# Three placement edits in an eight-core encoder layer: the PSUM turn of gate and up products, the bank of the masked scores, and the order of the last down blocks

## The chip, the cores and the metric

The kernel runs on the 8 cores of one Trainium2 chip. Each core takes one prompt stream of 8192 frames and two short sample streams of 32 frames, with its own copy of every weight; no core talks to another. The time is that of the slowest core, in device microseconds. The engines are called PE (TensorE; PEld is its weight load), DVE (VectorE), ACT (ScalarE), POOL (GpSimd) and SP (SyncE, which here issues DMAs).

## What is computed

One encoder layer, with RMSNorms before and after each sub-layer. Cut from the reference:

```python
h = rmsnorm(x, g_pre_mix)
z = h @ w_in                                  # (.., 2560): u | q | f | i | g
y_pool = pool_mix(u_ext, n_valid, w_pool, pool_scale)    # windows of 2, 4, 8, 16 frames
...
b = jnp.cumsum(logf, axis=2)                  # HGRN2, chunk by chunk
attn = jnp.einsum('bhtk,bhsk,bhtsk->bhts', q, k, decay)
o = jnp.einsum('bhts,bhsv->bhtv', attn, v) + jnp.einsum('bhtk,bhkv->bhtv', q * jnp.exp(b), S0)
S1 = jnp.exp(b_last[:, :, 0, :])[..., None] * S0 + jnp.einsum('bhsk,bhsv->bhkv', k_dec, v)
...
y_mix = jnp.concatenate([y_pool, y_hg], axis=-1) @ w_out
x = x + rmsnorm(y_mix, g_post_mix)
h2 = rmsnorm(x, g_pre_ffn)
f = (jax.nn.silu(h2 @ w_gate) * (h2 @ w_up)) @ w_down    # D_FF = 2816
x = x + rmsnorm(f, g_post_ffn)
```

Outputs are the frames of both groups and the last pooling rows and states.

## The kernel before

**Tiles.** The prompt stream is cut into 16 tiles of 512 frames, t = 1 to 16, and tile 0 is the 64 sample frames. A tile has four sub-tiles j of 128 frames, and a sub-tile four chunks of 32 frames, each of which moves the HGRN state on by one step.

**Stages.** Three tiles are in work at once. In period p, `plan_a(p)` runs the gate and up products of tile p (22 blocks of 128 channels, G and U for each, 8 matmuls of 512 columns per product; 44 in all, in the text called groups of 1.73 us) and puts the mixing of tile p+1 between them, one piece behind each G or U. `plan_b(p)` then runs the out projection F of tile p+1 (sub-tile by sub-tile, two halves of 512 columns), and the down products D of tile p in six weight blocks (nh, b): nh is the half of the output columns, b the part of the 2816 channels (8, 8 and 6 blocks of 128). Each block runs over the four sub-tiles, and the input projection W of tile p+2 stands between the D of blocks 2 to 6, eight matmuls behind each. In periods 15 and 16 there is no W.

**The order** is one list of items, written out by these planners, and each engine walks it and emits what is its own. An engine is a strict queue: a wait holds everything behind it. Waits are on counting semaphores; `Mono` leaves out a wait that an earlier one of the same engine already covers.

**Mixing a tile** (t of 3 and up, `sub_pieces`), per sub-tile j, with G or U products of the other tile between the pieces: P (key by value, one bank for each of four chunks, 4 to 7), S 0 and the pool product E, S 1, then OY(j-1), a piece later A (the scores of 128 by 128 frames for four heads, one bank) and S 2, two pieces later O (masked scores by values, bank 3) and S 3, then Q (query by state, added to O's bank) and OS. On DVE, A is the masking into `attm` (L1199), S is a subtraction off P's bank and a product with the decay (L1218, L1221), and OY writes `yhg` (L1235) and so empties O's bank.

**Banks.** PSUM has eight, and `put` gives each product one and remembers who held it before; `take` on PE waits for the eviction of that one. G, U and (from tile 3 on) E go round banks 0, 1, 2 by a counter that runs through all tiles. F uses banks 0 and 1 for even sub-tiles and 2 and 3 for odd ones, D sub-tile j uses bank j, W banks 4 and 7, O bank 3, and A bank 3 too in these tiles. Tile 1 has 88 products in the turn (with tile 0's), tiles 2 to 15 have 44 and four E, tile 16 has 44. In the kernel before, the last U of tiles 2 to 15 falls on bank 0. The eviction of G is a SiLU on ACT into `sgate` (L1107), that of U a product on DVE into `hT` (L1271).

A of sub-tile 0 waits for the keys (`gb_nk`), the queries (`gq_mul`) and the eviction of bank 3 by the down blocks; A of the others for `oy_done` alone.

**The end of a tile.** Behind the last D of a sub-tile come DQ (the sum of squares on ACT, L1115; on DVE the sum into `stat`, L1290, and the eviction into `fb1`, L1295) and DX (the power on POOL, L1393; two updates of the frames on DVE, L1304 and L1305; the store of the sub-tile by a DMA that POOL issues, L1400). `fb1` is one buffer, so DQ of the next sub-tile waits on DVE for DX of this one, and POOL holds the next power behind its wait for DX and the store.

**Weights** stream through a ring of four slots of 1 MB, loaded by SP (L1436) as soon as the block four before is used up.

Of the kernel before, what the change touches and what calls it, by code (L numbers as in the profile page):

```python
# [77 lines left out]
def quad(t):  # L78

    return t >= 3  # L80


def pair_of(t, k):
# [140 lines left out]
def plan_b(p, NT):  # L224
    t1, t2 = p + 1, p + 2
    main = []
    side = {}
    if t1 <= NT:
        for j in range(4):
            main += [("F", t1, j, 0), ("F", t1, j, 1)]  # L230
        if by_dma(("TL", t1)):
            side.setdefault(3, []).append(("TLM", t1, 3))
        for j in range(4):
            side.setdefault(2 * j + 1, []).append(("FQ", t1, j))
            side.setdefault(2 * j + 3, []).append(("FR", t1, j))
            side.setdefault(2 * j + 5, []).append(("N2S", t1, j))
            if by_dma(("N2T", t1, j)):
                side.setdefault(3 * j + 7, []).append(("N2C", t1, j))
                side.setdefault(3 * j + 8, []).append(("N2T", t1, j))
                side.setdefault(3 * j + 14, []).append(("N2M", t1, j))  # L240
            else:
                side.setdefault(2 * j + 7, []).append(("N2C", t1, j))
                side.setdefault(2 * j + 9, []).append(("N2T", t1, j))
    withw = t2 <= NT
    order_w = [None, "q", "f", "v", "u", "g"]
    for k, (nh, b) in enumerate(((0, 0), (0, 1), (0, 2), (1, 0), (1, 1), (1, 2))):
        wb = order_w[k] if withw else None
        wu = w_units(t2, wb) if wb else []
        if p == 1:
            main.append(("D", 0, nh, b, 0))  # L250
            if b == 2:
                side.setdefault(len(main) - 1, []).append(("DQ", 0, nh, 0))
                if nh == 1:
                    side.setdefault(len(main), []).append(("DX", 0, 0))
        for j in range(4):
            main.append(("D", p, nh, b, j))
            if b == 2:
                side.setdefault(len(main) - 1, []).append(("DQ", p, nh, j))
            if wu:
                main.append(wu[j])  # L260
            if b == 2 and nh == 1:
                side.setdefault(len(main) - 1, []).append(("DX", p, j))
            if wb == "f":
                at = len(main) - 1 + 2 * j
                side.setdefault(at, []).extend([("GA", t2, j), ("GM", t2, j)])
                side.setdefault(at + 2, []).append(("GB", t2, j))
                if by_dma(("NK", t2)):
                    side.setdefault(at + 2, []).append(("NK", t2, j))
    if withw and t2 == NT:
        side.setdefault(len(main), []).append(("UO", t2))  # L270
    return merge(main, side)
# [80 lines left out]
def build_program(NT=NT_FULL):  # L352
# [128 lines left out]
    for it in items:  # L481
        k = it[0]
        if k == "W":
            put(rotation["W"] % early if it[1] < 3 else (4, 7)[rotation["W"] % 2], it)
            rotation["W"] += 1
        elif k in ("G", "U"):
            put(rotation["GU"] % 3, it)
            rotation["GU"] += 1
        elif k == "O":
            put(2 if it[1] == 0 else 3, it)  # L490
            early = 2 if it[1] == 0 else early
        elif k == "OY" and it[1] == 0:
            early = 3
        elif k == "P":
            for c in pair_of(it[1], it[3]):
                put(4 + c if quad(it[1]) else (4, 6, 7)[rotation["P"] % 3], (k, it[1], it[2], c))
                rotation["P"] += 1
        elif k == "E" and quad(it[1]):
            put(rotation["GU"] % 3, it)
            rotation["GU"] += 1  # L500
        elif k in ("A", "E") or (k in ("NK", "TL", "N1T") and not by_dma(it)):
            put(4 + it[2] if k == "N1T" and it[1] == 2 else 3 if k == "A" and quad(it[1]) else 5, it)
        elif k == "N2T" and not by_dma(it):
            put(5 if it[1] == 2 else 5 + it[2] % 2, it)
        elif k == "F":
            put(2 * f_pair(it[1], it[2]) + it[3], it)
        elif k == "D" and it[3] == 0:
            put(6 if it[1] == 0 else it[4], (k, it[1], it[2], it[4]))
        elif k == "WPT":
            put(0, it)  # L510
        elif k == "WF":
            for g in range(4):
                put(rotation["W"] % 3, (k, it[1], g))
                rotation["W"] += 1
# [793 lines left out]
    def gpsimd_program(h):  # L1308
# [12 lines left out]
        for it in items:  # L1321
# [54 lines left out]
            elif k == "GM":  # L1376
# [5 lines left out]
                if t == 2:  # L1382
# [3 lines left out]
                h.tensor_tensor(qf_of(t)[:, hd, 0:T], src[:, hd, 0:T], E1[:, 0:T], ALU.mult).then_inc(S["gq_mul"], 1)  # L1386
                h.tensor_copy(dec_of(t)[:, hd, 0:T // CH],
                              E1[:, 0:T].rearrange("p (c t) -> p c t", t=CH)[:, :, CH - 1]).then_inc(S["gq_dec"], 1)
            elif k == "DX":
                t, j = it[1], it[2]  # L1390
                P = pt(t)
                q.wait_ge(S["d_ss"], no(*it))
                h.tensor_tensor(stat_of(t)[0:P, 60 + j:61 + j], stat_of(t)[0:P, 56 + j:57 + j], mhalf[0:P, 0:1], ALU.pow).then_inc(  # L1393
                    S["d_rstd"], 1)
                q.wait_ge(S["d_x"], no(*it))
                if t == 0:
                    h.dma_start(out=ys_d, in_=xs_sb[:, :]).then_inc(S["st_ys"], 16)
# [178 lines left out]
```

## Time and profile before

| | us |
|---|---|
| median of 3 runs | 2925.92 (2924.97 to 2925.97) |
| the profiled execution | 2926.74 |
| its span, slowest core (core 2) | 2925.2 |
| spans of the other cores | 2919.0 to 2922.1 |
| PE busy | 2797.4 (96%) |
| DVE busy | 1579.9 (54%) |
| ACT busy | 1145.2 (39%) |
| POOL busy | 434.0 (15%) |

The rows below are read from core 2. A row of the timeline is a run of instructions of one line: its start from the span's start, its length, and in brackets how long the engine sat idle before it and what ended that. On PE the length of a row holds the pipeline of its last matmul too, so rows of a stream overlap; the chain of work that ended last has each one only up to the start of the next. "issue" before a weight load only means that no semaphore explains the gap in loads.

### The profile page before, as it was taken

Reading aid. Unit: us, or ns where it says so; the run is one execution under the profiler, and the core shown is the slowest. Engines: PE = TensorE matmul, PEld = TensorE weight load, DVE = VectorE, ACT = ScalarE, POOL = GpSimd, SP = SyncE. Lnnn points to the kernel's source line nnn. Section 1 sums busy time; section 2 is a strip of 40 time slices with the busy share of each in tenths; the row PEclk is TensorE's granted clock in tenths of the full one; section 3 lists DMA queues with packets and bytes.
Section 4 is the critical chain, followed back from the end, with each engine's and each line's share of the span. In section 5 each row is a group of like instructions: output and inputs, shape, how many; then the busy total and the mean of one; then the engine's idle time right before and its main releaser. Section 6 shows DMA issues by size and latency. Waiting matters only on the chain.

```text
span 2925.2 us, 47208 instructions; the slowest of 8 cores (2919.0 to 2925.2 us)
## 1 busy us (share of the span) xinstructions
PE 2797.4 (96%) x15856; PEld 1285.9 (44%) x15856; DVE 1579.9 (54%) x2143; ACT 1145.2 (39%) x2450; POOL 434.0 (15%) x740
## 2 busy tenths in 40 slices
PE   5868999999999999999999999999999999999997
PEld 2324444444444444444444444444444444444443
DVE  4454455555655555565556556555655655555422
ACT  5444324344352434435253443524344252433311
POOL 2121110111111011111101111110111111010100
PEclk9879999999999999999999999999999999999999
DMA  8348876566656656665565656566566656655552
GB/s 208 66 101 204 222 204 208 161 211 168 222 162 187 205 163 208 172 221 160 188 201 160 216 173 221 158 186 204 162 216 173 221 155 187 204 160 191 159 183 98
DMA packets 258247, 531.60 MB, mean 182 GB/s; under 512 B 188141, under 2 KB 188589, under 8 KB 211034
## 3 DMA queue, kind: packets, MB, share of 16 engines
q1 hardware_dynamic: 244314, 469.47, 52.1%
q0 software_dynamic: 13696, 59.10, 7.9%
q8 instruction: 133, 2.18, 0.3%
q14 instruction: 104, 0.85, 0.1%
HBM read 450.41 MB, written 59.34 MB: 174 GB/s over the span
## 4 chain that ended last, share of the span: by engine, by line
PE 89%; DVE 5%; issue 3%; ACT 1%; DMA 1%; POOL 0%; DVEq 0%; SPq 0%; ACTq 0%; POOLq 0%
PE psum L919 39%; PE psum L933 20%; PE psum L798 11%; PE psum L908 8%; PE psum L792 8%; DVE fb L1189 1%; DVE S L1218 1%; PE psum L845 1%; PE psum L862 1%; PE psum L887 1%; DMA xb<-x 1%; DVE yhg L1235 1%; DVE hT L1271 1%; DMA ring<-win_s 0%; PE psum L820 0%
## 5 line engine op out<-in xcount | busy, mean ns | idle before, releaser
L919 PE MATMUL psum<-actF,ring 128*128 128x512 bf16 x5632 | 1273.4, 380 | 15.5 <-DVE hT L1271 6.2
L919 PEld LDWEIGHTS psum<-actF,ring 128*128 128x128 bf16 x5632 | 528.9, 98 | 626.2 <-issue 31.9
L933 PE MATMUL psum<-ring,hT 128*128 128x512 bf16 x2816 | 654.3, 379 | 0.0
L1271 DVE TENSOR_TENSOR hT<-sgate,psum 128x512 bf16<-128x512 bf16 x352 | 241.7, 687 | 524.1 <-PE psum L919 444.3
L933 PEld LDWEIGHTS psum<-ring,hT 128*128 128x128 bf16 x2816 | 275.0, 98 | 332.2 <-issue 2.1
L798 PE MATMUL psum<-ring,actT 128*128 128x512 bf16 x1440 | 341.1, 381 | 1.6 <-DMA ring<-win_s 1.6
L1107 ACT ACTIVATE sgate<-psum 128x512 bf16<-128x512 f32 x374 | 212.8, 569 | 317.0 <-PE psum L919 316.8
L1053 ACT ACTIVATE Sbf<-S 128x512 bf16<-128x512 f32 x248 | 155.9, 629 | 443.1 <-DVE S L1221 401.1
L1313 POOL TENSOR_SCALAR stat<-stat 128x1 f32<-128x1 f32 (+2 forms) x218 | 57.7, 265 | 1322.2 <-ACT junk L1061 719.4
L908 PE MATMUL psum<-ring,yT 128*128 128x512 bf16 x1024 | 226.8, 382 | 17.7 <-DVE hT L1271 14.2
L792 PE MATMUL psum<-actT,ring 128*128 128x512 bf16 x960 | 228.6, 383 | 1.5 <-DVE actT L1154 1.5
L798 PEld LDWEIGHTS psum<-ring,actT 128*128 128x128 bf16 x1440 | 141.0, 98 | 172.6 <-issue 5.2
L1189 DVE RECIPROCAL fb<-tE 128x512 f32<-128x512 f32 x56 | 187.4, 3347 | 4.8 <-DVE tE L1178 4.8
L1315 POOL TENSOR_TENSOR stat<-stat,cst 128x1 f32<-128x1 f32 (+2 forms) x218 | 184.2, 845 | 34.3 <-POOL stat L1313 3.1
L1221 DVE TENSOR_TENSOR S<-S,dec 128x512 f32<-128x512 f32 x248 | 171.7, 692 | 26.6 <-DVE S L1218 0.9
L1218 DVE TENSOR_TENSOR S<-S,psum 128x512 f32<-128x512 f32 x240 | 163.6, 682 | 30.3 <-ACT Sbf L1053 29.7
L908 PEld LDWEIGHTS psum<-ring,yT 128*128 128x128 bf16 x1024 | 99.6, 98 | 143.4 <-issue 28.5
L1249 DVE TENSOR_TENSOR fb<-psum,gpm_bc 128x1024 f32<-128x1024 f32 (+1 forms) x65 | 79.6, 1225 | 132.0 <-ACT junk L1082 132.0
L792 PEld LDWEIGHTS psum<-actT,ring 128*128 128x128 bf16 x960 | 94.5, 99 | 116.6 <-issue 5.5
L1143 DVE TENSOR_TENSOR actF<-actF,cst 128x1024 bf16<-128x1024 bf16 x56 | 77.6, 1393 | 123.3 <-DMA actF<-xn 123.2
L1386 POOL TENSOR_TENSOR qf<-qf,tE 128x512 bf16<-128x512 bf16 x56 | 65.0, 1162 | 519.8 <-DVE tE L1178 519.8
L1115 ACT ACTIVATE junk<-psum 128x512 bf16<-128x512 f32 (+1 forms) x130 | 77.6, 597 | 132.7 <-PE psum L933 132.6
(174 smaller groups left out, 2135.4 us busy)
## 6 DMA issues: line engine op xcount, KB each, us to landing
ring<-wgu_s SPq DMA_DIRECT2D x165, 1024.0 KB, 5.6
ring<-win_s SPq DMA_DIRECT2D x70, 1024.0 KB, 6.7
ring<-wdn_s SPq DMA_DIRECT2D x60, 1024.0 KB, 5.0
xb<-x SPq DMA_DIRECT2D x64, 512.0 KB, 7.3
y<-xb POOLq DMA_DIRECT2D x64, 512.0 KB, 5.9
ring<-wout_s SPq DMA_DIRECT2D x30, 1024.0 KB, 6.6
ring<-wdn_s SPq DMA_DIRECT2D x30, 768.0 KB, 5.4
ring<-w_gu POOLq DMA_DIRECT2D x11, 1024.0 KB, 13.2
```

The source lines that it names most:

```text
L792: ins = h.matmul(bank(it)[:, 0:T], sv[:, kc, i * 128:(i + 1) * 128], aT[:, kc, 0:T], start=(kc == 0), stop=(kc == 7))
L798: ins = h.matmul(bank(it)[0:P, :], aT[:, kc, i * 128:i * 128 + P], sv[:, kc, :], start=(kc == 0), stop=(kc == 7))
L908: ins = h.matmul(bank(it)[0:P, :], yT_of(t)[:, kc, j * 128:j * 128 + P], sv[:, kc, :], start=(kc == 0), stop=(kc == 7))
L919: ins = h.matmul(bank(it)[:, 0:T], sv[:, 0 if k == "G" else 1, kc, lo:lo + 128], actF_of(t)[:, kc, 0:T], start=(kc == 0), stop=(kc == 7))
L933: ins = h.matmul(bank(key)[0:P, :], hT_of(t)[:, fc, j * 128:j * 128 + P], sv[:, f, :], start=(fc == 0), stop=(fc == NFC - 1))
L1053: h.activation(Sbf[g % 4][:, :, :], S_out(t, j, c), AF.Copy).then_inc(S["s_bf"], 1)
L1107: h.activation(sgate[:, g % 2, 0:T], bank(it)[:, 0:T], AF.Silu).then_inc(S["g_evac"], 1)
L1189: h.reciprocal(tE2[:, 0:T], E1[:, 0:T]).then_inc(S["gb_rec"], 1)
L1218: h.tensor_tensor(So, Si, bank(("P", t, j, c)).rearrange("p (h v) -> p h v", h=4), ALU.subtract).then_inc(S["s_sub"], 1)
L1221: h.tensor_tensor(So, So, dec_of(t)[:, :, cg:cg + 1].to_broadcast([128, 4, 128]), ALU.mult).then_inc(S["s_mul"], 1)
L1271: h.tensor_tensor(hT_of(t)[:, fc, 0:T], sgate[:, g % 2, 0:T], bank(it)[:, 0:T], ALU.mult).then_inc(S["u_hm"], 1)
L1315: h.tensor_tensor(stat_of(t)[0:P, out:out + n], stat_of(t)[0:P, e:e + n], mhalf[0:P, 0:n], ALU.pow).then_inc(osem, 1)
```

## The change

Three edits.

1. `gate_bank` sets the counter of the turn at the first G of each tile of 1 and up, so that the tile's last product lands on bank 2. For tile 1 the first G moves from bank 0 to bank 2, for tiles 2 to 15 from bank 1 to bank 0, and tile 16 starts on bank 1 as it did.
2. A of tiles 3 and up goes to bank 4, the bank of chunk 0's P, in place of bank 3, O's bank.
3. In period 16 the down products of the last two weight blocks, (1, 1) and (1, 2), run sub-tile by sub-tile, 8 matmuls of the one and 6 of the other, with the sub-tile's DQ and DX behind them. For that, POOL's power moves from the item DX to DQ of the second half, for all tiles.

```diff
@@ -78,6 +78,12 @@
 def quad(t):
 
     return t >= 3
+
+
+def gate_bank(t, NT):
+
+    n = 2 * NFC * (2 if t == 1 else 1) + (4 if t < NT and quad(t + 1) else 0)
+    return (2 - (n - 1)) % 3
 
 
 def pair_of(t, k):
@@ -246,6 +252,8 @@
     for k, (nh, b) in enumerate(((0, 0), (0, 1), (0, 2), (1, 0), (1, 1), (1, 2))):
         wb = order_w[k] if withw else None
         wu = w_units(t2, wb) if wb else []
+        if p == NT and nh == 1 and b > 0:
+            continue
         if p == 1:
             main.append(("D", 0, nh, b, 0))
             if b == 2:
@@ -266,6 +274,10 @@
                 side.setdefault(at + 2, []).append(("GB", t2, j))
                 if by_dma(("NK", t2)):
                     side.setdefault(at + 2, []).append(("NK", t2, j))
+    if p == NT:
+        for j in range(4):
+            main += [("D", p, 1, 1, j), ("D", p, 1, 2, j)]
+            side.setdefault(len(main) - 1, []).extend([("DQ", p, 1, j), ("DX", p, j)])
     if withw and t2 == NT:
         side.setdefault(len(main), []).append(("UO", t2))
     return merge(main, side)
@@ -484,6 +496,8 @@
             put(rotation["W"] % early if it[1] < 3 else (4, 7)[rotation["W"] % 2], it)
             rotation["W"] += 1
         elif k in ("G", "U"):
+            if k == "G" and it[2] == 0 and it[1] > 0:
+                rotation["GU"] = gate_bank(it[1], NT)
             put(rotation["GU"] % 3, it)
             rotation["GU"] += 1
         elif k == "O":
@@ -499,7 +513,7 @@
             put(rotation["GU"] % 3, it)
             rotation["GU"] += 1
         elif k in ("A", "E") or (k in ("NK", "TL", "N1T") and not by_dma(it)):
-            put(4 + it[2] if k == "N1T" and it[1] == 2 else 3 if k == "A" and quad(it[1]) else 5, it)
+            put(4 + it[2] if k == "N1T" and it[1] == 2 else 4 if k == "A" and quad(it[1]) else 5, it)
         elif k == "N2T" and not by_dma(it):
             put(5 if it[1] == 2 else 5 + it[2] % 2, it)
         elif k == "F":
@@ -1386,12 +1400,14 @@
                 h.tensor_tensor(qf_of(t)[:, hd, 0:T], src[:, hd, 0:T], E1[:, 0:T], ALU.mult).then_inc(S["gq_mul"], 1)
                 h.tensor_copy(dec_of(t)[:, hd, 0:T // CH],
                               E1[:, 0:T].rearrange("p (c t) -> p c t", t=CH)[:, :, CH - 1]).then_inc(S["gq_dec"], 1)
-            elif k == "DX":
-                t, j = it[1], it[2]
-                P = pt(t)
-                q.wait_ge(S["d_ss"], no(*it))
+            elif k == "DQ" and it[2] == 1:
+                t, j = it[1], it[3]
+                P = pt(t)
+                q.wait_ge(S["d_ss"], no("DX", t, j))
                 h.tensor_tensor(stat_of(t)[0:P, 60 + j:61 + j], stat_of(t)[0:P, 56 + j:57 + j], mhalf[0:P, 0:1], ALU.pow).then_inc(
                     S["d_rstd"], 1)
+            elif k == "DX":
+                t, j = it[1], it[2]
                 q.wait_ge(S["d_x"], no(*it))
                 if t == 0:
                     h.dma_start(out=ys_d, in_=xs_sb[:, :]).then_inc(S["st_ys"], 16)
```

**The boundary on PE.** The end of tile 2's gate and up products (L919, `actF` by `ring`) and the start of tile 3's out projection (L908, `yT` by `ring`), before:

```order
L919 MATMUL psum<-actF,ring1 128x512 [waits u_hm]
L919 MATMUL psum<-actF,ring1 128x512 x7
L919 MATMUL psum<-actF,ring1 128x512 [waits g_evac]
L919 MATMUL psum<-actF,ring1 128x512 x7
L908 MATMUL psum<-ring2,yT 128x512 [waits tl_evac,ld_ring2,u_hm]
L908 MATMUL psum<-ring2,yT 128x512 x7
L908 MATMUL psum<-ring3,yT 128x512 [waits ld_ring3]
L908 MATMUL psum<-ring3,yT 128x512 x7
L908 MATMUL psum<-ring2,yT 128x512 [waits tl_evac,g_evac]
L908 MATMUL psum<-ring2,yT 128x512 x7
L908 MATMUL psum<-ring3,yT 128x512 [waits oy_done]
```

The same place in the change, where these lines have become L933 and L922:

```order
L933 MATMUL psum<-actF,ring1 128x512 [waits u_hm]
L933 MATMUL psum<-actF,ring1 128x512 x7
L933 MATMUL psum<-actF,ring1 128x512 [waits g_evac]
L933 MATMUL psum<-actF,ring1 128x512 x7
L922 MATMUL psum<-ring2,yT 128x512 [waits tl_evac,ld_ring2,u_hm]
L922 MATMUL psum<-ring2,yT 128x512 x7
L922 MATMUL psum<-ring3,yT 128x512 [waits ld_ring3,g_evac]
L922 MATMUL psum<-ring3,yT 128x512 x7
L922 MATMUL psum<-ring2,yT 128x512 [waits tl_evac,u_hm]
L922 MATMUL psum<-ring2,yT 128x512 x7
L922 MATMUL psum<-ring3,yT 128x512 [waits oy_done]
```

The products stand in the same order; `u_hm` of the first F is now an earlier count (the U before the last), and the waits for the last G and the last U stand one and two products of F later.

**The scores on PE.** Sub-tile 1 of tile 3 beside tile 2's products: A is L845 and O is L873, before:

```order
L919 MATMUL psum<-actF,ring2 128x512 [waits ld_ring2,g_evac]
L919 MATMUL psum<-actF,ring2 128x512 x7
L919 MATMUL psum<-actF,ring2 128x512 [waits e_evac]
L919 MATMUL psum<-actF,ring2 128x512 x7
L845 MATMUL psum<-qf,nkT 128x128 [waits oy_done]
L845 MATMUL psum<-qf,nkT 128x128 x3
L919 MATMUL psum<-actF,ring2 128x512 [waits u_hm]
L919 MATMUL psum<-actF,ring2 128x512 x7
L919 MATMUL psum<-actF,ring2 128x512 [waits g_evac]
L919 MATMUL psum<-actF,ring2 128x512 x7
L873 MATMUL psum<-v_bf,attm 128x128 [waits a_evac]
L873 MATMUL psum<-v_bf,attm 128x128 x3
```

In the change, where they are L859 and L887:

```order
L933 MATMUL psum<-actF,ring2 128x512 [waits ld_ring2,g_evac]
L933 MATMUL psum<-actF,ring2 128x512 x7
L933 MATMUL psum<-actF,ring2 128x512 [waits e_evac]
L933 MATMUL psum<-actF,ring2 128x512 x7
L859 MATMUL psum<-qf,nkT 128x128 [waits s_sub]
L859 MATMUL psum<-qf,nkT 128x128 x3
L933 MATMUL psum<-actF,ring2 128x512 [waits u_hm]
L933 MATMUL psum<-actF,ring2 128x512 x7
L933 MATMUL psum<-actF,ring2 128x512 [waits g_evac]
L933 MATMUL psum<-actF,ring2 128x512 x7
L887 MATMUL psum<-v_bf,attm 128x128 [waits a_evac,oy_done]
L887 MATMUL psum<-v_bf,attm 128x128 x3
```

A waits for the state's subtraction (`s_sub`) in place of OY, and O waits for OY as well as for the masked scores.

**The last down blocks on PE.** Tile 16, weight blocks in `ring1` and `ring2`, before:

```order
L933 MATMUL psum<-ring0,hT 128x512 [waits d_evac]
L933 MATMUL psum<-ring0,hT 128x512 x7
L933 MATMUL psum<-ring1,hT 128x512 [waits ld_ring1]
L933 MATMUL psum<-ring1,hT 128x512 x31
L933 MATMUL psum<-ring2,hT 128x512 [waits ld_ring2]
L933 MATMUL psum<-ring2,hT 128x512 x23
L1493 UNCONDITIONAL_BRANCH
```

In the change (L947 is the down product):

```order
L947 MATMUL psum<-ring0,hT 128x512 [waits d_evac]
L947 MATMUL psum<-ring0,hT 128x512 x7
L947 MATMUL psum<-ring1,hT 128x512 [waits ld_ring1]
L947 MATMUL psum<-ring1,hT 128x512 x7
L947 MATMUL psum<-ring2,hT 128x512 [waits ld_ring2]
L947 MATMUL psum<-ring2,hT 128x512 x5
L947 MATMUL psum<-ring1,hT 128x512 x8
L947 MATMUL psum<-ring2,hT 128x512 x6
L947 MATMUL psum<-ring1,hT 128x512 x8
L947 MATMUL psum<-ring2,hT 128x512 x6
L947 MATMUL psum<-ring1,hT 128x512 x8
L947 MATMUL psum<-ring2,hT 128x512 x6
```

The same 56 products, now alternating between the two slots. On DVE, ACT, POOL and SP the instructions and their waits stand in the same order in both kernels. Beyond what is shown, E and O of sub-tile 0 wait for an eviction of the down products (`d_evac`) in the change, and the first U of tile 1 for one more eviction of F.

## Rows read from the trace of the kernel before

**Rows 1.** Stretches: us; busy PE, PEld, DVE, ACT, POOL; PEclk, DMA, GB/s

```profile
603.00:774.00 171.00, 169.74 (x947) 77.48 (x944) 97.69 (x131) 69.10 (x146) 25.74 (x42) 1.00 0.61 188
...
2868.00:2906.00 38.00, 38.00 (x178) 17.25 (x176) 5.67 (x10) 4.81 (x14) 0.56 (x1) 1.00 0.24 84
```

**Rows 2.** Waits, whole trace: engine, line waited for, total us, times, longest us

```profile
PEld psum L845 <- issue: 27.4, 46, 1.8
...
PE psum L908 <- DVE hT L1271: 14.2, 14, 1.0
...
PE psum L845 <- DVE yhg L1235: 3.8, 14, 0.6
```

**Rows 3.** Timeline behind tile 5: start, us, engine, line, [idle before, releaser]

```profile
1019.77 7.07 PE L919 MATMUL psum<-actF,ring 128*128 128x512 bf16 x32
...
1023.57 0.69 DVE L1271 TENSOR_TENSOR hT<-sgate,psum 128x512 bf16<-128x512 bf16 x1 [1.63 <-PE psum L919]
...
1027.02 0.69 DVE L1271 TENSOR_TENSOR hT<-sgate,psum 128x512 bf16<-128x512 bf16 x1 [1.63 <-PE psum L919]
...
1027.85 13.97 PE L908 MATMUL psum<-ring,yT 128*128 128x512 bf16 x64 [1.01 <-DVE hT L1271]
```

**Rows 4.** Chain that ended last, beside tile 5: start us, us, what

```profile
943.46 1.73 PE psum L919 x8
...
952.86 0.22 PE psum L845 x4
...
970.05 0.37 PE psum L845 x4
...
1005.00 0.37 PE psum L845 x4
```

**Rows 5.** Timeline, from tile 4's last down block into tile 5

```profile
939.79 0.68 DVE L1295 TENSOR_TENSOR fb<-psum,gpf_bc 128x512 f32<-128x512 f32 x1
...
943.30 1.89 PE L919 MATMUL psum<-actF,ring 128*128 128x512 bf16 x8
```

**Rows 6.** Timeline beside tile 5: the scores A of tile 6

```profile
952.48 0.43 PEld L845 LDWEIGHTS psum<-qf,nkT 128*128 128x128 bf16 x4
...
968.77 1.12 DVE L1235 SCALAR_TENSOR_TENSOR yhg<-psum,stat,sgg 128x128 bf16<-128x128 f32 x4
...
970.01 0.24 PEld L845 LDWEIGHTS psum<-qf,nkT 128*128 128x128 bf16 x4 [0.45 <-issue]
...
982.67 0.68 DVE L1218 TENSOR_TENSOR S<-S,psum 128x512 f32<-128x512 f32 x1
...
986.38 1.12 DVE L1235 SCALAR_TENSOR_TENSOR yhg<-psum,stat,sgg 128x128 bf16<-128x128 f32 x4
...
987.65 0.38 PE L845 MATMUL psum<-qf,nkT 128*128 128x128 bf16 x4 [0.25 <-DVE yhg L1235]
...
988.21 0.69 DVE L1199 TENSOR_TENSOR attm<-psum,cst 128x512 bf16<-128x512 f32 x1
...
991.11 0.42 PEld L873 LDWEIGHTS psum<-v_bf,attm 128*128 128x128 bf16 x4
```

**Rows 7.** Timeline, last sub-tile of tile 4 (squares, store)

```profile
941.88 0.60 ACT L1115 ACTIVATE junk<-psum 128x512 bf16<-128x512 f32 x1 [0.70 <-PE psum L933]
...
946.68 0.57 POOL L1400 DMA_DIRECT2D y<-xb  x1 [2.15 <-DVE xb L1305]
```

**Rows 8.** Timeline, tail of tile 16

```profile
2903.86 0.56 POOL L1393 TENSOR_TENSOR stat<-stat,cst 128x1 f32<-128x1 f32 x1 [104.26 <-DVE stat L1290]
...
2906.58 0.60 ACT L1115 ACTIVATE junk<-psum 128x512 bf16<-128x512 f32 x1 [0.61 <-PE psum L933]
...
2907.16 0.57 POOL L1393 TENSOR_TENSOR stat<-stat,cst 128x1 f32<-128x1 f32 x1
...
2916.48 0.57 POOL L1400 DMA_DIRECT2D y<-xb  x1 [2.15 <-DVE xb L1305]
```

**Rows 9.** Timeline of SP's queue in the last tile

```profile
2875.43 7.23 SPq L1436 DMA_DIRECT2D ring<-wdn_s  x2
```

More of the change, by code:

```diff
@@ L1388, in gpsimd_program @@
                               E1[:, 0:T].rearrange("p (c t) -> p c t", t=CH)[:, :, CH - 1]).then_inc(S["gq_dec"], 1)
+            elif k == "DQ" and it[2] == 1:
+                t, j = it[1], it[3]
+                P = pt(t)
+                q.wait_ge(S["d_ss"], no("DX", t, j))
+                h.tensor_tensor(stat_of(t)[0:P, 60 + j:61 + j], stat_of(t)[0:P, 56 + j:57 + j], mhalf[0:P, 0:1], ALU.pow).then_inc(
+                    S["d_rstd"], 1)
             elif k == "DX":
                 t, j = it[1], it[2]
-                P = pt(t)
-                q.wait_ge(S["d_ss"], no(*it))
-                h.tensor_tensor(stat_of(t)[0:P, 60 + j:61 + j], stat_of(t)[0:P, 56 + j:57 + j], mhalf[0:P, 0:1], ALU.pow).then_inc(
-                    S["d_rstd"], 1)
                 q.wait_ge(S["d_x"], no(*it))
```

## The prediction

> **What bounds the kernel now.** I read the views in this order: the stretches, the waits of TensorE (PE), the timeline at each wait, and the last microseconds. In a period of the steady part TensorE is busy 169.74 of 171.00 us, at a granted clock of 1.00; so it is at 38.00 of 38.00 us in the last products, without a pause in them [rows 1]. TensorE sets the time there, and the kernel can only become faster where TensorE pauses or after its last product. The waits name the pauses: 14 of 1.0 us before L908 (the out projection) until an hT product of L1271 is done, and 14 that sum to 3.8 us before L845 (the scores A) until yhg of L1235 is done [rows 2]; the others lie in the start and at the head of tile 16, which the change leaves as they are. After the last product there is a tail of some 19 us, which I take up below.
>
> **Part 1, the turn of the gate and up banks.** Before, the last U product of tiles 2 to 15 lands on bank 0, and the first out projection F(t1,0,0) needs bank 0. TensorE ends L919 at 1019.77 + 7.07 = 1026.84, the DVE product of that U runs from 1027.02 to 1027.71, and L908 starts at 1027.85 [rows 3]: 1.01 us of idle time. What is late is start to start, though. A 512-column product in a stream starts 0.216 us after the one before it (1.73 us for 8 of them in the chain) [rows 4], and its own row is 0.379 long (1.89 us for 8: 7 x 0.216 + 0.379) [rows 5]. The last L919 product thus started at 1026.46, the next product could have started at 1026.68, and it started 1.17 us later.
>
> The Trainium skill (TensorE: Matmul & The Clock Gate, Part 2, steps 4 and 5) says why these differ: the drain of a product overlaps the fill of the next only in a stream, so a pause exposes it. By the idle column alone this part would be 14 x 1.01 = 14.1 us; by the starts, which the rows above bear out, it is more.
>
> After, bank 0 holds the U before the last, whose DVE product ended at 1023.57 + 0.69 = 1024.26 [rows 3], 2.4 us before it is wanted; bank 1 holds the last G, wanted one group of 1.73 us later; and bank 2 holds the last U, wanted two groups of 1.73 us after its end, when its DVE product took 0.9. Nothing of the boundary is late then. The evictions behind F follow F's own ends, so they move along with it. Sum: 14 x 1.17 = **16.4 us**. At the first of the 15 boundaries the last product is the sample tile's short U; now the DVE product two groups of short products earlier is needed, which starts about as late, so little is left of the gain: I put 0.1 us, between 0 and one of the full pauses.
>
> The turn puts a new wait before the pool product E of sub-tile 0: it takes bank 2 from the down product of sub-tile 2, evicted at 939.79 + 0.68 = 940.47, while TensorE starts the new tile's first gate product only at 943.30 [rows 5], and E stands two groups behind that. That costs nothing, and would cost only what the eviction were late by, beyond 6 us. Tile 16 keeps its turn (it starts on bank 1 in both), and with it the pauses at its head.
>
> **Part 2, the masked products A on bank 4.** Before, A(j) goes to bank 3, behind O(j-1), which OY(j-1) on DVE empties. A of sub-tile 2 pays 0.25 us in the open: it starts at 987.65, when yhg is done at 986.38 + 1.12 = 987.50 [rows 6]. But A of sub-tiles 1 and 3 waits as well, only that the weights' load shows it and no idle row does: at sub-tile 1 OY ends at 968.77 + 1.12 = 969.89 and the load starts at 970.01, at the end of the product before; at sub-tile 0, which doesn't wait, it starts at 952.48, before the product ahead has ended [rows 6]. The chain prices it: four A products take 0.22 us at sub-tile 0, and 0.37 at 1 and at 3 [rows 4], and 0.38 as the timeline has them at 2 [rows 6]. The waits count 46 such gaps before L845's loads [rows 2], and 3 x 14 is 42. So a late A costs 0.15, and that of sub-tile 2 another 0.25 (0.61 in one tile): 42 x 0.15 + 3.8 = **10.1 us**.
>
> The same page of the Trainium skill (Part 2, step 1) has weight loads pulled ahead of running products; a wait that is still open stops that, and the loads at 952.48 and 970.01 show both cases. By the 3.8 us of the waits alone this part would be worth a third.
>
> What A waits for instead is S(j,0) off bank 4: at sub-tile 2 that DVE operation is done at 982.67 + 0.68 = 983.35, 4 us before A. OY(j-1) is now waited for by O(j), whose load starts at 991.11; yhg was done at 987.50 and attm, the other thing that O needs, ends at 988.21 + 0.69 = 988.90 [rows 6]. Both covers are over 2 us. The order on DVE, ACT, POOL and SP is the same row by row, so no queue has new work ahead of a waiting instruction. The next user of bank 4, P(j+1), stands five groups behind A. If the cover of O were gone, the wait would come back at O, at its present price.
>
> **Part 3, the last tile's last down blocks.** Before, sub-tiles end 6 products (1.30 us) apart, while each one's tail on the other engines takes 3.30 us: pow at 2903.86, DX on DVE, the store on POOL, the next pow at 2907.16 [rows 8]. Four tails queue up behind the one POOL queue; the last squares begin at 2906.58 and the last store is issued at 2916.48, 9.90 us later [rows 8]. After, sub-tiles end 14 products, or 3.03 us, apart. That is the spacing of every earlier tile, where 6 down products and 8 of the input projection alternate, and there the last sub-tile's squares begin at 941.88 and its store is issued at 946.68: 4.80 us [rows 7]. The 3.30 still are longer than 3.03, so each sub-tile falls behind by 0.27, and these 4.80 hold that. So 9.90 - 4.80 = **5.1 us**. What follows the last store (8.7 us to the end of the span) I take as it is: the bounds are 0, if something else ended the span, and 5.9, if no sub-tile fell behind (3 x 0.27 more). The pow that is split off from DX keeps its place on POOL, as nothing stands between the two there. Both last weight blocks must be in the ring at once. The second is now first needed after 8 of the last 56 products, 48 or 10.4 us before the end, at about 2896 (the last squares begin at 2906.58 [rows 8]); its load is issued by 2875.43 + 7.23 = 2882.66 [rows 9], 13 us earlier. That costs nothing, unless a load took longer than this.
>
> **Sum.** 16.4 + 0.1 + 10.1 + 5.1 = 31.7 us. The profiled execution took 2926.74 us, 1.5 more than its span and 0.8 more than the median, so it would take 2895.0, and the median goes from 2925.9 to **2894.2 us**, 1.1% less. The period of a tile would fall by 1.17 + 3 x 0.15 + 0.25 = 1.87 us.
>
> **Rivals.** (a) Only the open pauses of A go, because its new wait on S holds back the weights' load as the old one did. Sub-tile 0, whose A has three waits in the order of before and still an early load [rows 6], speaks against that. 6.3 us are missing: 2900.5. (b) The boundary finds another wait, such as a weight block or the transposed yhg of the last sub-tile (at F(3,0), six groups on). No row shows one of them near, but the place was covered by a stall until now. 16.4 us missing: 2910.6. (c) The tail keeps its length because the span's end hangs on something else than the last store: 2899.3. (d) The other side: a denser TensorE loses its clock. A stretch of the length of a tile is busy to 99.3% already at a granted clock of 1.00, and the last products to 100% [rows 1], which speaks against it. Its price is high: whatever runs at the lower level (1.2 instead of 2.4 GHz) takes twice its time, so that 32 us of work at that level, a fifth of one tile, eat the gain; one whole tile would give 2894 + 170 = 3064. The Trainium skill (same page, Part 1) has a peak-current limiter that acts once three cores of a die run dense products; these rows show no granted clock between the levels with eight of them running. (e) The change does not do what it says, as some bank turn is shifted by an E that I count wrongly: then part 1 is nil, parts 2 and 3 stay, and the time is that of (b).
>
> **How the numbers follow.** My forecast has 0.80; (a) 0.07, (b) with (e) 0.05, (c) 0.05, (d) 0.02, and 0.01 for gains that cancel. The forecast's own range is 2892 to 2898, by the bounds of the first boundary and the tail and a run's spread of about 1 us. The range reaches over (c) and (a) to 2902. A measurement of this kernel tells about 0.2% (6 us) from no change: faster by more than that 0.97, within it 0.01, slower 0.02.
>
> **What would show it.** Right: no row "L908 (now L922) waits for hT", and none of A for yhg; four A products at 0.22 us in every sub-tile; a period 1.9 us shorter; stores of the last tile 3.3 us apart with the last one 4.8 us after the last squares. Wrong: a new row of waits before O for yhg or attm (part 2 moved), F waiting at its second or third group (part 1 moved), A at 0.37 without an open wait (rival a), a last store early and the same end (rival c), or a granted clock under 1.00 in the steady part (rival d).

## The result and the profile after

| | before | after |
|---|---|---|
| median of the runs, us | 2925.5 | 2893.2 |
| the profiled execution, us | 2926.74 | 2893.21 |
| its span, slowest core, us | 2925.2 (core 2) | 2891.7 (core 7) |
| spans of the other cores, us | 2919.0 to 2922.1 | 2883.5 to 2890.9 |
| PE busy, us | 2797.4 | 2789.5 |

The change takes 32.3 us off, to 0.989 of the time before (95% interval 0.9866 to 0.9914); 31.7 were forecast. The 2893.2 rests on two executions of 2893.21 and 2893.27 us; two others (2964.3 and 3410.8 us), in which the mean granted clock of one die was 0.96 and 0.83 against 0.99 on the other, are left out.

Below, line numbers are those of the changed kernel, 14 higher: L933 for the gate and up products (and W), L922 for F, L859 for A, L887 for O, L947 for the down products, L1285 for `hT`, L1249 for `yhg`.

**A tile at full speed.** The stretches again, from the start of one tile's out projection to the start of the next one's, with the same columns as [rows 1], and the last down products:

```profile
850.32:1019.25 168.93, 168.93 (x946) 77.71 (x944) 97.40 (x130) 69.33 (x146) 25.74 (x42) 1.00 0.63 190
```

```profile
2840.00:2878.00 38.00, 38.00 (x177) 17.06 (x175) 9.03 (x16) 4.83 (x14) 2.84 (x5) 1.00 0.28 103
```

TensorE is busy for all of the 168.93 us, and the granted clock is 1.00 in both stretches: the upper of its two levels. Of the 1.3 us of pause that a period had before [rows 1] nothing is left.

**The waits of TensorE**, whole trace, the lines on which the two turns rested (engine, line waited for, total us, times, longest us):

```profile
PE psum L933 <- DVE hT L1285: 6.2, 11, 1.4
...
PE psum L922 <- DVE yhg L1249: 2.1, 1, 2.1
...
PE psum L922 <- DVE hT_s L1285: 0.6, 1, 0.6
```

The 14 waits of F for `hT` and the 14 of A for `yhg` [rows 2] are gone, and no row has come in their place: none of O, no new one of E, none of F at a later group. The 2.1 us of F for `yhg` is one wait in the start, and it reads the same in the kernel before. Of the 11 for `hT` the longest (1.4) is in the head of tile 16 (experiment 6 shows its rows), the others in the start. The last is the first boundary, behind the sample tile.

**The boundary**, behind tile 4, in the timeline (compare [rows 3]):

```profile
847.04 0.69 DVE L1285 TENSOR_TENSOR hT<-sgate,psum 128x512 bf16<-128x512 bf16 x1 [1.63 <-PE psum L933]
...
849.94 2.04 PEld L922 LDWEIGHTS psum<-ring,yT 128*128 128x128 bf16 x10
850.16 2.11 PE L922 MATMUL psum<-ring,yT 128*128 128x512 bf16 x9
...
850.50 0.69 DVE L1285 TENSOR_TENSOR hT<-sgate,psum 128x512 bf16<-128x512 bf16 x1 [1.63 <-PE psum L933]
```

F has no idle time ahead of it and starts before the last U's DVE product has even begun (850.50); what it needs now ended at 847.04 + 0.69 = 847.73. The start of 850.16 lies 0.16 ahead of 850.32, where the row of the last U ends: in a stream each row overlaps the next by that much. Its weights are loaded at 849.94, while the last U still runs.

**The scores**: the same chain as in [rows 4], beside tile 5, and the weights of sub-tile 1 in the timeline, to be held against the 970.01 of [rows 6]:

```profile
946.05 0.22 PE psum L859 x4
...
963.25 0.22 PE psum L859 x4
...
980.44 0.22 PE psum L859 x4
...
997.64 0.22 PE psum L859 x4
```

```profile
961.97 1.12 DVE L1249 SCALAR_TENSOR_TENSOR yhg<-psum,stat,sgg 128x128 bf16<-128x128 f32 x4
962.87 0.42 PEld L859 LDWEIGHTS psum<-qf,nkT 128*128 128x128 bf16 x4
963.08 0.39 PE L859 MATMUL psum<-qf,nkT 128*128 128x128 bf16 x4
```

All four have 0.22 us in the chain. The load starts at 962.87, while OY still runs until 963.09; it has no idle time before it. The chain needs a word here: where rows overlap, it begins a row where the row before it ends, and not at the row's own start. A starts at 963.08, 0.17 ahead of the 963.25 of the chain, and its own length is 0.39. In the kernel before it was 0.38 at sub-tile 2 [rows 6], with 0.37 or 0.38 in the chain. So the four products are no faster now; they start earlier against the product ahead of them.

**The period.** The starts of F in the chain, in order (64 products of F each; where F doesn't wait, its own start lies 0.16 before the chain's):

```profile
850.32 13.81 PE psum L922 x64
1019.25 13.81 PE psum L922 x64
...
2708.53 13.81 PE psum L922 x64
```

They are 168.93 us apart, as are the last eleven periods on average ((2708.53 - 850.32) / 11). Before, most were 170.82 apart: 1.89 less per tile.

**The tail** (compare [rows 8]): the last three stores, the last squares, and the last update.

```profile
2876.36 0.57 POOL L1416 DMA_DIRECT2D y<-xb  x1 [2.15 <-DVE stat L1304]
...
2878.25 0.60 ACT L1129 ACTIVATE junk<-psum 128x512 bf16<-128x512 f32 x1 [2.33 <-PE psum L947]
...
2879.67 0.58 POOL L1416 DMA_DIRECT2D y<-xb  x1 [2.15 <-DVE stat L1304]
...
2881.67 0.75 DVE L1319 SCALAR_TENSOR_TENSOR xb<-fb,stat,xb 128x512 f32<-128x512 f32 x1
2882.97 0.57 POOL L1416 DMA_DIRECT2D y<-xb  x1 [2.15 <-DVE xb L1319]
```

From the last squares to the last store it is 2882.97 - 2878.25 = 4.72 us, against 9.90. The stores are 3.31 and 3.30 apart. From the last store to the end of the span it is 8.7 us, as before.

**The account.** The two profiled spans differ by 33.5 us. Between the first and the last start of F lie 2406.69 us before and 2378.20 after, 28.5 less: 14 x 1.89 = 26.5; 0.8 for five tiles that were longer than 170.82 before (one by 0.36, where A had its 0.61 wait); and 1.2 in the first stretch that are not the change's. The core read before lost 1.4 us more there than the one read in the run of experiment 3, where edits 1 and 2 are undone (185.25 against 183.86); 0.16 of it goes into the chain's way of counting a start without a wait. The tail gives 5.2. The starts and the last period sum to 0.2 the other way.

### The profile page after: what moved, and what is told of

Its sections match the earlier page's. It is cut to its first block, busy times and chain, and to the rows that moved or that the text cites. A ratio compares the mean times of both kernels' runs of the same rounds, so it can differ in the third digit from the quotient of the medians.

```text
span 2891.7 us, 47252 instructions; the slowest of 8 cores (2883.5 to 2891.7 us)
## 1 busy us (share of the span) xinstructions
PE 2789.5 (96%) x15856; PEld 1290.0 (45%) x15856; DVE 1578.6 (55%) x2143; ACT 1147.4 (40%) x2450; POOL 433.2 (15%) x740
## 4 chain that ended last, share of the span: by engine, by line
PE 92%; DVE 2%; issue 2%; DMA 1%; ACT 1%; POOL 1%; SPq 0%; DVEq 0%; ACTq 0%; POOLq 0%
PE psum L933 42%; PE psum L947 21%; PE psum L812 11%; PE psum L922 8%; PE psum L806 7%; DMA xb<-x 1%; PE psum L876 1%; PE psum L901 1%; PE psum L834 1%; PE psum L859 1%; PE psum L887 0%; DVE fb L1203 0%; DVE hT L1285 0%; POOL stat L1407 0%; DVE xb L1319 0%
## 5 line engine op out<-in xcount | busy, mean ns | idle before, releaser
L933 PE MATMUL psum<-actF,ring 128*128 128x512 bf16 x5632 | 1273.6, 380 | 16.5 <-DVE hT L1285 6.2
L933 PEld LDWEIGHTS psum<-actF,ring 128*128 128x128 bf16 x5632 | 529.3, 98 | 627.1 <-issue 33.0
L947 PE MATMUL psum<-ring,hT 128*128 128x512 bf16 x2816 | 654.4, 379 | 0.0
L1285 DVE TENSOR_TENSOR hT<-sgate,psum 128x512 bf16<-128x512 bf16 x352 | 241.7, 687 | 515.5 <-PE psum L933 435.4
L947 PEld LDWEIGHTS psum<-ring,hT 128*128 128x128 bf16 x2816 | 275.0, 98 | 332.1 <-issue 2.1
L922 PE MATMUL psum<-ring,yT 128*128 128x512 bf16 x1024 | 226.9, 382 | 3.4 <-DVE yhg L1249 2.1
L922 PEld LDWEIGHTS psum<-ring,yT 128*128 128x128 bf16 x1024 | 100.6, 99 | 125.9 <-issue 7.7
```

The source lines that it names most:

```text
L922: ins = h.matmul(bank(it)[0:P, :], yT_of(t)[:, kc, j * 128:j * 128 + P], sv[:, kc, :], start=(kc == 0), stop=(kc == 7))
L933: ins = h.matmul(bank(it)[:, 0:T], sv[:, 0 if k == "G" else 1, kc, lo:lo + 128], actF_of(t)[:, kc, 0:T], start=(kc == 0), stop=(kc == 7))
L947: ins = h.matmul(bank(key)[0:P, :], hT_of(t)[:, fc, j * 128:j * 128 + P], sv[:, f, :], start=(fc == 0), stop=(fc == NFC - 1))
L1285: h.tensor_tensor(hT_of(t)[:, fc, 0:T], sgate[:, g % 2, 0:T], bank(it)[:, 0:T], ALU.mult).then_inc(S["u_hm"], 1)
```

## The experiments

The theory: each part gives what its term says, by the waits that it removes, and they add up. The times are ratios to runs of the kernel before on the same chip; since the cores' spans of one execution lie some 6 to 8 us apart by their starts (16 in experiment 4; in the changed kernel core 6 is 8.2 us shorter than core 7 and starts its first F 8.2 us earlier), I read each part from its period or its tail, which mostly repeat to a few hundredths, and take the times as the check. All periods are compared with the 170.82 of before.

**1. The turn alone.** The other two edits are undone in the changed kernel:

```diff
-        if p == NT and nh == 1 and b > 0:
-            continue
...
-    if p == NT:
-        for j in range(4):
-            main += [("D", p, 1, 1, j), ("D", p, 1, 2, j)]
-            side.setdefault(len(main) - 1, []).extend([("DQ", p, 1, j), ("DX", p, j)])
...
-            put(4 + it[2] if k == "N1T" and it[1] == 2 else 4 if k == "A" and quad(it[1]) else 5, it)
+            put(4 + it[2] if k == "N1T" and it[1] == 2 else 3 if k == "A" and quad(it[1]) else 5, it)
```

> Part 1 alone: the turn of the gate and up banks as in the change, the scores A on bank 3 and the last down blocks as before. Theory (a pause costs its start-to-start delay of 1.17 us at each of 14 boundaries, and nothing else becomes late): 16.5 us less than before, about 2909.0. Rival (only the idle column of 1.01 us goes): 14.2 less, 2911.3. Rival (the boundary finds another wait once the old one is gone, unless A also changes): about 2925.5, with a new wait before the out projection. In the profile: no wait of the out projection for hT in tiles 3 and up, and the 14 pauses of A for yhg still there.

Measured: 2910.1 to 2912.8 us, ratio 0.9943 (0.9927 to 0.996), some 17 us less. The chain and the waits (F is L916 here, A L853):

```profile
1365.25 13.81 PE psum L916 x64
1534.89 13.81 PE psum L916 x64
```

```profile
PE psum L853 <- DVE yhg L1243: 3.8, 14, 0.6
```

The period is 169.64, or 1.18 less; the term said 1.17, where the idle column alone would have given 1.01. There is no wait of F for `hT`, and A has its 3.8 us as before. Part 1 is worth 14 x 1.18 = 16.5 us, and the start-to-start reading is the right one.

**2. The bank of the scores alone.** The turn and the last down blocks are undone:

```diff
-            if k == "G" and it[2] == 0 and it[1] > 0:
-                rotation["GU"] = gate_bank(it[1], NT)
```

> Part 2 alone: the scores A on bank 4, the rest as before. Theory (each late A costs 0.15 us for its weights not loaded ahead, and the one of sub-tile 2 its pause of 0.25 besides): 10.1 us less than before, 2915.4. Rival (only the open pauses count): 3.8 less, 2921.7. In the profile: four A products at 0.22 us in every sub-tile, and the 14 pauses of 1.01 us before the out projection still there.

Measured: 2915.4 to 2916.7 us, ratio 0.996 (0.9943 to 0.9976), some 12 us less. The scores (L851) in the chain beside tile 5, and two starts of F (L914), two tiles apart:

```profile
967.23 0.22 PE psum L851 x4
...
1001.63 0.22 PE psum L851 x4
...
1026.19 10.74 PE psum L914 x49
...
1366.38 10.74 PE psum L914 x49
```

```profile
PE psum L914 <- DVE hT L1277: 14.1, 14, 1.0
```

Every A has 0.22 us in the chain, and the waits of F are all there. The period is (1366.38 - 1026.19) / 2 = 170.10, or 0.72 less; the term said 0.70. With part 1's 1.18 that makes 1.90, and the whole change has 1.89: the two parts add up. Over 14 tiles it is 10.1 us, to which the one long tile of before adds 0.3.

**3. The last down blocks alone.** Both turns are undone, and the sub-tile order of period 16 stays.

> Part 3 alone: the last two down blocks of tile 16 sub-tile by sub-tile, the rest as before. Theory (the tails no longer queue up on POOL): 5.1 us less than before, 2920.4, with the last store 4.8 us after the last squares begin. Rival (the end of the span hangs on something else): no change, 2925.5.

Measured: 2921.1 to 2923.4 us in six executions, ratio 0.9977 (0.9964 to 0.999), some 7 us less, 3 to 11 by the interval. The period is 170.81. The last squares and the last store:

```profile
2906.12 0.60 ACT L1127 ACTIVATE junk<-psum 128x512 bf16<-128x512 f32 x1 [2.33 <-PE psum L945]
...
2910.85 0.57 POOL L1414 DMA_DIRECT2D y<-xb  x1 [2.14 <-DVE xb L1317]
```

4.73 us between them, against 9.90, so 5.2 less; the span ends at 2919.6, 8.75 after the store. The end of the span follows the last store: rival (c) falls.

**4. Another turn.** In the changed kernel the tiles end on bank 1 in place of bank 2; then bank 0, which F wants first, holds the last G.

```diff
-    return (2 - (n - 1)) % 3
+    return ((2 if t == NT else 1) - (n - 1)) % 3
```

> The change whole, but the turn of tiles 1 to 15 ends on bank 1 in place of bank 2 (tile 16 as it is). The last U then is wanted by the second group of the out projection, 1.73 us after its end, where its DVE product and the semaphores take 0.9 to 1.0. Theory (all that counts is that the release comes before the product that needs the bank): the same time as the change, 2893.3. Rival (bank 2 itself matters, as the bank that is wanted last): slower by up to the old 16.4 us.

Measured: 2894.3, 2895.8 and 2901.4 us, ratio 0.9895 (0.9878 to 0.9911), which is the change's own 0.989. Two starts of F in the chain:

```profile
857.72 13.81 PE psum L922 x64
...
1026.65 13.81 PE psum L922 x64
```

168.93 us, to the hundredth the change's, and no wait of F for `hT`. The gain is not that of bank 2: both turns do that leave the last U off the bank that F wants first, as the last G's SiLU and a U two groups back are both done in time. Only behind the sample tile's short products does F wait for the SiLU now, for 0.3 us.

**5. The old wait on the new bank.** Is it the bank or the wait that pays in part 2? A stays on bank 4, but waits for OY of the sub-tile before as well:

```diff
                 q.wait_ge(S["gq_mul"], no("GM", t, 3))
+                if quad(t) and j > 0:
+                    q.wait_ge(S["oy_done"], no("OY", t, j - 1))
                 take(it)
```

> The change whole, with the scores A on bank 4, but A of sub-tiles 1 to 3 again waits for OY of the sub-tile before, as it did on bank 3. Theory (the gain of part 2 is that of the wait, not of the bank): 10.1 us slower than the change, 2903.4, with A at 0.37 us and 14 pauses for yhg. Rival (bank 3 itself was dear, since O and A shared it): as fast as the change, 2893.3.

Measured: 2906.2 to 2911.5 us, ratio 0.9938 (0.9919 to 0.9958), some 14 us more than the change by the ratios. Waits and scores (A is L861 here, F L924):

```profile
PE psum L861 <- DVE yhg L1251: 5.4, 14, 0.7
```

```profile
951.91 0.22 PE psum L861 x4
...
969.20 0.38 PE psum L861 x4
...
986.94 0.38 PE psum L861 x4
...
1004.39 0.38 PE psum L861 x4
...
1366.46 13.81 PE psum L924 x64
...
1536.42 13.81 PE psum L924 x64
```

The 0.38 is back at three sub-tiles of four, though the bank is the new one. So it is the wait. The timeline says how it costs. Sub-tile 1 in the kernel before, and then here:

```profile
970.04 0.38 PE L845 MATMUL psum<-qf,nkT 128*128 128x128 bf16 x4
```

```profile
967.83 1.12 DVE L1251 SCALAR_TENSOR_TENSOR yhg<-psum,stat,sgg 128x128 bf16<-128x128 f32 x4
...
969.20 0.38 PE L861 MATMUL psum<-qf,nkT 128*128 128x128 bf16 x4
```

In the kernel before, OY ended at 969.89 [rows 6] and A started 0.15 us later, at 970.04; at sub-tile 2 it was 987.50 and 987.65 [rows 6], again 0.15, and at sub-tile 3 it reads 0.14. A start without a wait would have come 0.16 ahead of the end of the row before (970.05 [rows 4]), so A of sub-tile 1 was 0.15 late, and as it still began before that row ended, no idle row shows it. Here OY ends at 967.83 + 1.12 = 968.95, and A starts 0.25 behind it (0.25 to 0.28 at the three sub-tiles).

The loss is larger than the term: the period is 169.96, or 1.03 above 168.93, where 0.70 was expected. The starts of A in the chain are 17.29, 17.74 and 17.45 us apart, and in the changed kernel 17.20, 17.19 and 17.20; so the chain slips by 0.09, 0.55 and 0.25 in turn, and the last adds its 0.16 behind it: 1.05. In the kernel before, the idle time ahead of A of sub-tile 2 was 0.25, here the pause is 5.4 / 14 = 0.39, and some 0.10 of idle time stands ahead of the other two. Each of the three A products thus starts 0.10 or a little more further behind OY than the old wait alone made it, and that is the missing 0.3. That A here goes through two waits (the state's and OY's), where it had one, is my reading of the 0.10; no run takes the two waits apart.

**6. The same order one tile earlier.** The pauses at the head of tile 16 (0.50, 1.46 and 1.36 us of idle time in the timeline of the changed kernel) come because period 15 has no W between its last down products either, so that the evictions on DVE pile up. The sub-tile order for period 15 too:

```diff
-        if p == NT and nh == 1 and b > 0:
+        if p >= NT - 1 and nh == 1 and b > 0:
...
-    if p == NT:
+    if p >= NT - 1:
```

> The change, and tile 15's last two down blocks in sub-tile order too (there is no input projection between them either). Theory: the tails of DQ and DX of tile 15 no longer queue up, so the three pauses at the head of tile 16 (0.49 and 1.46 us for fb, 1.36 for hT, with 0.16 each for the pipeline) go: 3.8 us less than the change, 2889.5. Rival (a weight block that is held longer delays the load of tile 16's third gate block): the pauses are replaced by one for the ring, and nothing is gained or some us lost.

Measured: 2889.2 and 2890.0 us, ratio 0.9874 (0.9831 to 0.9916). The times alone don't tell it from the change; the timeline does. The head of tile 16, in the changed kernel and then in this one:

```profile
2760.83 1.89 PE L933 MATMUL psum<-actF,ring 128*128 128x512 bf16 x8 [0.50 <-DVE fb L1309]
...
2764.18 5.34 PE L933 MATMUL psum<-actF,ring 128*128 128x512 bf16 x24 [1.46 <-DVE fb L1309]
...
2770.88 9.44 PE L933 MATMUL psum<-actF,ring 128*128 128x512 bf16 x43 [1.36 <-DVE hT L1285]
```

```profile
2721.98 38.15 PE L947 MATMUL psum<-ring,hT 128*128 128x512 bf16 x176
...
2759.96 40.31 PE L933 MATMUL psum<-actF,ring 128*128 128x512 bf16 x186
```

The three pauses are gone. From the last start of F to the last squares it is 2874.24 - 2708.33 = 165.91 us, and in the changed kernel 2878.25 - 2708.53 = 169.72: 3.81 less. Idle time and three fills of 0.16 make 3.32 + 0.48 = 3.80, so the rule of part 1 holds for these pauses as well.

**7. The last tile's stores by SP.** In the tail the POOL queue is what paces: power, wait for DX, store, next power. Here SP issues the four stores of tile 16; they count on a semaphore of their own, and the end of the kernel waits for it.

```diff
             elif k == "DX":
                 t, j = it[1], it[2]
+                if t == NT:
+                    continue
                 q.wait_ge(S["d_x"], no(*it))
...
+            elif k == "DX" and it[1] == NT:
+                t, j = it[1], it[2]
+                q.wait_ge(S["d_x"], no(*it))
+                r0 = (t - 1) * TT + j * 128
+                h.dma_start(out=y_d[r0:r0 + 128, :], in_=x_of(t, j)).then_inc(S["st_last"], 16)
```

> The change, with the four stores of tile 16 issued by SP in place of POOL. Theory: the power of the next sub-tile no longer stands behind a store on POOL, so no sub-tile falls behind and the last update of the frames ends 0.7 to 0.9 us earlier; if a store takes as long from there: 2892.4. Rival (a store from SP takes longer from issue to the end than one from POOL): no gain or a loss of 1 to 2 us. The last store to the end of the span took 8.7 us by POOL.

Measured: 2887.6 to 2888.9 us, ratio 0.9868 (0.984 to 0.9897), some 6 us less than the change by the ratios, whose intervals overlap; the tail decides:

```profile
2874.68 0.55 POOL L1407 TENSOR_TENSOR stat<-stat,cst 128x1 f32<-128x1 f32 x1 [2.47 <-DVE stat L1304]
...
2876.55 0.60 ACT L1129 ACTIVATE junk<-psum 128x512 bf16<-128x512 f32 x1 [2.33 <-PE psum L947]
...
2877.70 0.55 POOL L1407 TENSOR_TENSOR stat<-stat,cst 128x1 f32<-128x1 f32 x1 [2.47 <-DVE stat L1304]
...
2879.09 0.75 DVE L1319 SCALAR_TENSOR_TENSOR xb<-fb,stat,xb 128x512 f32<-128x512 f32 x1
...
2880.34 0.38 SPq L1506 DMA_DIRECT2D nh_p<-S  x1
```

The powers are now 3.02 us apart, the spacing of TensorE's sub-tiles, and from the last squares to the end of the last update it is 2879.84 - 2876.55 = 3.29 us, in the changed kernel 2882.42 - 2878.25 = 4.17: 0.88 less, as expected. What I did not expect is behind it. The span ends at 2886.1, 6.3 us after that update; with the store on POOL it ended 2891.7 - 2882.42 = 9.3 us after it. The waits of SP's queue in the last microseconds, in the changed kernel and then here, show a part of it in the wait that closes the program:

```profile
SPq L1509 <- PEq L1509: 5.6, 1, 5.6
```

```profile
SPq L1517 <- PEq L1517: 2.2, 1, 2.2
```

The waits for TensorE's own queue name no cause by themselves, as TensorE had ended long before. The data isn't what takes longer. The stretches from 2886.00 to the end of the changed kernel, and from 2883.00 to the end here, move nothing any more:

```profile
2886.00:2891.70 5.70, 0.00 (x0) 0.00 (x0) 0.00 (x0) 0.00 (x0) 0.00 (x0) 0.50 0.00 0
```

```profile
2883.00:2886.10 3.10, 0.00 (x0) 0.00 (x0) 0.00 (x0) 0.00 (x0) 0.00 (x0) 0.50 0.00 0
```

So with the last stores issued by POOL the program closes some 2.6 to 3 us later, after the last byte has moved. It is so on every core: 9.2 to 9.3 us from the last update to the end on all eight in the changed kernel, 6.2 to 6.3 on all eight here. The Trainium skill (DMA: Bandwidth & Descriptors, Specifications) puts the first byte of a POOL transfer at some 1 us and that of an SP one at some 0.6. An advantage of that size would lie ahead of the data, and most of the 3 us lie behind it; from issue to landing the last store of frames takes 2.9 us by POOL and 2.7 by SP.

What the close waits for stays open. The edit moves three things at once. The stores change their queue. SP also sends the prompt's final state (`nh_p`) only behind them, at 2880.34 in place of 2854.41, so that this and not the frames lands last, at 2883.2. And POOL is done earlier: its last instruction ends at 2883.54 in the changed kernel and at 2878.25 here. Measured from POOL's last instruction the ends lie 8.2 and 7.9 us behind, nearly the same. So the traces fit a close that takes longer after a POOL store, and they fit one that hangs on when POOL is done, whoever stores. No run parts the two.

**8. Both tails together**, experiments 6 and 7 in one kernel.

> The change with both further edits, tile 15's down blocks in sub-tile order and tile 16's stores by SP. Theory: the two gains lie in different places and add up: 4.6 us less than the change, 2888.7. Rival: as for each of them alone.

Measured: 2884.0, 2884.1, 2884.2 and 2887.4 us, ratio 0.9858 (0.9834 to 0.9881). By the traces it is 3.81 less ahead of the last squares (2872.87 - 2706.96 = 165.91) and 3.9 less behind them (2882.4 - 2872.87 = 9.5 against 13.4): 7.7 us less than the change, and the ratios say 9, with intervals that overlap. It is the fastest version of this study, some 42 us below the kernel before by its ratio.

## Why the prediction was right

**The bound and the terms.** TensorE set the time, and what the change took out of its pauses came off the time. Term by term, the forecast and what was measured: part 1 per boundary 1.17 and 1.18; part 2 per tile 0.70 and 0.72; together 1.87 and 1.89; the tail 5.1 and 5.2. The sum of 31.7 came out as 32.3; of this rest of 0.6 the two turns' 0.02 per tile are 0.3, and the others are within what the runs scatter.

**Start to start, not idle.** The step that a reader would most easily miss was to count a pause as 1.17 and not as the 1.01 of its row. Experiment 1 (1.18) and experiment 6 (three other pauses, 3.81 for 3.32 of idle time) bear it out. The step in which the Trainium skill's account (TensorE: Matmul & The Clock Gate, Part 2) lay beside this, a drain that overlaps the next fill only in a stream, agrees with both.

**A wait that no idle row shows.** The term of 42 x 0.15 rested on late weight loads alone. The changed kernel and experiment 2 took them away, and A fell from 0.37 to 0.22 in the chain everywhere; experiment 5 brought the wait back and the 0.38 with it. The size was right, and the reading of it was not quite: the prediction has 0.15 as the price of weights that are not loaded ahead. By the timeline A starts 0.14 to 0.15 us behind OY's end, wait by wait, and its load 0.03 ahead of A. What it loses is the 0.16 by which it would overlap the row before, the same 0.16 that a pause costs beyond its idle time, and more if OY ends later: 0.41 at sub-tile 2 before, 0.25 at sub-tiles 1 and 3 in experiment 5. That it came to 0.15 at two sub-tiles of three is where OY ends there, and no fixed price; that one number served for both was luck. Rival (a), that the new wait on S holds the load back as well, falls with this: 0.22 at all four sub-tiles.

**The covers.** E's new wait, O's wait for OY and the ring load of the last block were put at nothing, and no row of waits shows any of them. Nothing came up from behind the boundary either: rivals (b) and (e) would have left a period of 170.1, which is experiment 2's. Experiment 4 shows how much room there is: the turn may end on bank 1 as well as on bank 2.

**The first boundary** was put at 0.1 us; its wait went from 0.74 to 0.61.

**The tail.** The store came 4.72 us after the last squares (4.8 forecast), stores 3.3 apart, the 8.7 behind it unchanged. Taking those 8.7 as given was right for this change, but it was a thing that I did not question: experiment 7 takes 3 us off the way from the last update to the end by moving the stores off POOL.

**The clock.** Rival (d) had the high price. In the profiled execution TensorE is busy for all of the 168.93 us on six cores and for 167.70 on the other two, whose traces hold some 20 matmuls fewer, at a granted clock of 1.00 on all eight. The Trainium skill (TensorE: Matmul & The Clock Gate, Part 1) has a limiter that takes a die to 13/16 of the clock once three of its cores run dense products. The rows of this execution show nothing between the two levels and do not bear that out; they decide for this execution alone.

**Where expectations missed.** Three of the experiments did: experiment 5's return of the wait (0.70 per tile expected, 1.03 measured, since each A was some 0.1 later than in the kernel before), experiment 7's tail (under 1 us expected, 3.9 measured, since the close of the program became shorter too), and with it experiment 8 (4.6 expected, 7.7 measured).

## What to carry to other kernels

Where an engine is busy to 99%, price each of its pauses from start to start of the instructions around it, and look at the weight loads as well as at the idle column: a start that is late by less than the overlap with the row before (0.16 us here) costs time that no idle row shows. Let a turn of buffers end so that the first one needed afterwards is the one longest done; which of the others it ends on didn't matter here. Behind the last product the queue that does two jobs sets the pace, so spread the sub-tiles over the time that there is, and don't take the microseconds behind the last store as fixed.

## What the runs showed of the hardware

- Four 128-column products behind an open wait started 0.14 to 0.15 us after the end of the DVE operation that they waited for, and 0.25 to 0.28 after it where a second wait stood ahead of them. They were as long as without a wait (0.38 or 0.39). A start up to 0.16 us late left no idle time on TensorE's row.
- A pause costs 0.16 us more than its idle time, in both kinds seen (one of 1.01; three of 0.50 to 1.46).
- The program closed 6.3 us after the last update of the frames with the last four stores on SP's queue, and 9.3 us after it with them on POOL's; it closed 7.9 and 8.2 us after POOL's last instruction. No data moved in the last 3.1 and 5.7 us.
- Eight cores with TensorE busy for 168.93 (six of them) or 167.70 of 168.93 us kept a granted clock of 1.00 in the profiled execution.
